# The second projection in a new order, its compressed layer turned round, and the branch of the block-selecting attention first behind the causal loop

**Trace summary.** How to read it: one execution, slowest core, us unless ns; L and a number is a source line. 1 busy time by engine, 2 the same in 40 slices (tenths; PEclk the granted TensorE clock), 3 DMA queues, 4 the chain that set the end, 5 groups by cost and what they waited for, 6 DMA issues and landing times.

```text
span 1036.9 us, 12453 instructions
## 1 busy us (share of the span) xinstructions
PE 991.1 (96%) x4844; PEld 799.4 (77%) x4844; DVE 578.7 (56%) x847; ACT 493.9 (48%) x681; POOL 5.7 (1%) x13
## 2 busy tenths in 40 slices
PE   7999999999999989999999989899898999999995
PEld 5777888888878768888888868777566788888884
DVE  5554765555374454765654464435964766645433
ACT  6654543443364663644443354514667355534331
POOL 0000000000000000000000010000000000000000
PEclk9999999999999999999999999958999999999998
DMA  9615545455445304554546493322232455555541
GB/s 324 211 64 188 198 170 194 179 186 186 180 162 202 123 1 148 178 193 174 199 165 221 162 337 118 117 82 86 84 112 89 159 172 193 167 194 187 193 171 41
DMA packets 25925, 168.78 MB, mean 163 GB/s; under 512 B 2792, under 2 KB 3798, under 8 KB 6679
## 3 DMA queue, kind: packets, MB, share of 16 engines
q1 hardware_dynamic: 24647, 163.57, 44.8%
q0 software_dynamic: 1232, 4.57, 1.2%
HBM read 167.05 MB, written 1.08 MB: 162 GB/s over the span
## 4 chain that ended last, share of the span: by engine, by line
PE 90%; DVE 5%; ACT 3%; issue 1%; DMA 1%; SPq 0%; DVEq 0%; ACTq 0%
PE ps L1317 76%; PE ps L1761 2%; PE ps L1418 1%; PE ps L1600 1%; PE ps L1773 1%; DVE w_lo L805 1%; DMA raw<-in_in 1%; PE ps L1837 1%; PE ps L1919 1%; PE ps L1848 1%; PE ps L1663 1%; PE ps L1867 1%; ACT xn L390 1%; PE ps L1483 1%; PE ps L1492 1%
## 5 line engine op out<-in xcount | busy, mean ns | idle before, releaser
L805 DVE TENSOR_TENSOR w_lo<-raw,w_hi 128x2048 fp32r<-128x2048 f32 (+1 forms) x150 | 342.0, 2286 | 213.8 <-ACT w_hi L381 213.7
L381 ACT ACTIVATE w_hi<-raw 128x2048 fp32r<-128x2048 f32 (+1 forms) x150 | 286.1, 1915 | 191.5 <-DMA raw<-in_down 43.6
L1317 PE MATMUL ps<-w_hi,a_hi 128*128 128x512 f32 (+1 forms) x768 | 243.3, 398 | 9.3 <-DVE w_lo L805 6.7
L1317 PE MATMUL ps<-w_lo,a_hi 128*128 128x512 f32 (+1 forms) x768 | 237.1, 390 | 0.0
L1317 PE MATMUL ps<-w_hi,a_lo 128*128 128x512 f32 (+1 forms) x768 | 236.4, 389 | 0.0
L1317 PEld LDWEIGHTS ps<-w_hi,a_hi 128*128 128x128 f32 x768 | 140.0, 190 | 40.4 <-DVE w_lo L805 7.8
L1317 PEld LDWEIGHTS ps<-w_lo,a_hi 128*128 128x128 f32 x768 | 144.8, 189 | 30.5
L1317 PEld LDWEIGHTS ps<-w_hi,a_lo 128*128 128x128 f32 x768 | 144.6, 189 | 30.6
L1317 PE MATMUL ps<-w_hi,h_hi 128*128 128x512 f32 x304 | 96.2, 397 | 0.0
L1317 PE MATMUL ps<-w_lo,h_hi 128*128 128x512 f32 x304 | 95.5, 395 | 0.0
L1317 PE MATMUL ps<-w_hi,h_lo 128*128 128x512 f32 x304 | 95.4, 395 | 0.0
(11 more groups left out here) (234 smaller groups left out, 821.2 us busy)
## 6 DMA issues: line engine op xcount, KB each, us to landing
raw<-in_a_gu SPq DMA_DIRECT2D x22, 1024.0 KB, 4.8
raw<-in_b_gu SPq DMA_DIRECT2D x22, 1024.0 KB, 4.8
raw<-in_up SPq DMA_DIRECT2D x16, 1024.0 KB, 4.8
raw<-in_down SPq DMA_DIRECT2D x16, 1024.0 KB, 4.8
raw<-in_a_down SPq DMA_DIRECT2D x11, 1024.0 KB, 4.8
raw<-in_b_down SPq DMA_DIRECT2D x11, 1024.0 KB, 4.8
raw<-in_front SPq DMA_DIRECT2D x8, 1024.0 KB, 4.9
raw<-in_gates SPq DMA_DIRECT2D x8, 1024.0 KB, 4.8
```

The source lines that it names most:

```text
L381: A_(ring(w_hi, us)[:, 0:n], ring(raw, us)[:, 0:n], ACT.Copy).then_inc(s_hi, 1)
L805: V.tensor_tensor(ring(w_lo, us)[:, 0:n], ring(raw, us)[:, 0:n], ring(w_hi, us)[:, 0:n].bitcast(fp32), ALU.subtract).then_inc(s_lo, 1)
L1317: ins = MM(ps[:, b + T, 0:wd], chT(parts[ap_], c, T), wp[wp_][:, off:off + wd], start=(c == first and pn == 0), stop=(c == last and pn == 2))
```

**Old kernel.**

| what | value |
|---|---|
| median of three runs | 1043.09 us (1042.76 to 1043.79) |
| profiled execution, its own time | 1038.9 us |
| its span, which the trace covers | 1036.9 us |
| mean granted TensorE clock | 0.977 |
| TensorE busy | 991.1 us, 96% of the span |
| VectorE busy | 578.7 us, 56% |
| ScalarE busy | 493.9 us, 48% |
| chain that ended last | PE 90%, DVE 5%, ACT 3% |
| one low part of a weight unit (VectorE, L805) | 2286 ns on average |
| one high part (ScalarE, L381) | 1915 ns on average |

**Reference program.**

```python
def compress_blocks(kv, pe, w1, w2):
    blk = kv[:, idx] + pe[None, None, :, None, :]
    blk = blk.transpose(0, 1, 3, 2, 4).reshape(B, n_c, G, CMP_BLOCK * D)
    return jax.nn.gelu(blk @ w1) @ w2

def dsa_mixer(q_a, k_a, v_a, q_i, k_i, w_i, table_a):
    s_h = jnp.einsum('bqhd,bsd->bqhs', qi, k_i).astype(jnp.float32)
    score = jnp.einsum('bqh,bqhs->bqs', wi, jax.nn.relu(s_h))
    score = jnp.where(causal[None], score, -jnp.inf)
    _, idx = lax.top_k(score, k_top)
    ...

def nsa_mixer(q, kc, vc, ks, vs, kw, vw, gates, ...):
    kc_cmp = compress_blocks(kc, pe_k, w1_k, w2_k)
    vc_cmp = compress_blocks(vc, pe_v, w1_v, w2_v)
    ...
    o = (gb[:, :, 0, :, :, None] * o_c + gb[:, :, 1, :, :, None] * o_s
         + gb[:, :, 2, :, :, None] * o_w)

def second_block(x, ...):
    h = rmsnorm_2(x, norm_mix[l])
    proj = h @ w_in[l]
    q_a, k_a, v_a, q_i, k_i, w_i, q_b, kv_b, g_b, g_br = jnp.split(proj, split_pts, axis=-1)
    o_a = dsa_mixer(...)
    o_b = nsa_mixer(...)
    gate_a, gate_b = jnp.split(g_br, 2, axis=-1)
    mix = (jax.nn.sigmoid(gate_a) * (o_a @ w_branch_a[l])
           + jax.nn.sigmoid(gate_b) * (o_b @ w_branch_b[l]))
    x = x + mix @ w_out[l]
    h = rmsnorm_2(x, norm_mlp[l])
    x = x + jnp.square(jax.nn.relu(h @ w_mlp_in[l])) @ w_mlp_out[l]
    return rmsnorm_2(x, norm_final)
```

**Patch.** The projection does blocks 2, 3 and 1 first, then the compressed layer and the rest, and block 0 (`front_a`) in pieces between the index products. The compressed layer keeps the tokens as the loaded operand (66 columns: high and low parts side by side) and streams 256 weight columns, both parts; a small product with two stacked identities adds the parts. Index products cover only the causal columns, in three banks. Four of the eight steps of the top search, and the causal mask, stand ahead of the loop. All eight gate units are multiplied in pieces in and ahead of the loop. Sigmoid and tanh of the small tensors are made from exponentials. The branch of the block-selecting attention is projected first behind the loop. The norm's iteration has two fewer steps on its chain, and the low part of the fourth front unit is made before the second norm. The last projection ends row tile by row tile, and the last norm runs by tile, its two halves on VectorE and ScalarE.

```diff
-        ("b_out", 4, 2, "dve"), ("b_gu", 22, 11, "dve"), ("b_down", 11, 2, "dve"), ("front", 8, 4, "act"),
-        ("front_rest", 1, 1, "act"), ("cmp", 2, 0, ""), ("gates", 8, 4, "act"), ("branch_a", 2, 2, "dve"),
-        ("branch_b", 2, 2, "dve"), ("out2", 4, 2, "dve"), ("up2", 16, 8, "act"), ("down2", 16, 2, "dve")]
+        ("b_out", 4, 2, "dve"), ("b_gu", 22, 11, "dve"), ("b_down", 11, 2, "dve"), ("front", 6, 3, "act"),
+        ("cmp_k", 1, 0, ""), ("front_rest", 1, 1, "act"), ("cmp_v", 1, 0, ""), ("front_a", 2, 1, "act"),
+        ("gates", 8, 4, "act"), ("branch_b", 2, 2, "dve"),
+        ("branch_a", 2, 2, "dve"), ("out2", 4, 2, "dve"), ("up2", 16, 8, "act"), ("down2", 16, 2, "dve")]
 U0, G0, EMPTIED_BY, PAIR = {}, {}, [], []
...
+        def both_halves(us):
+            return w_both[:, :].rearrange("p (z s n) -> p z s n", z=2, s=NRAW)[:, :, us % NRAW, :]
...
+            split_hi(U0["front"] + 3)
             act.wait_ge(s_fin, 1)
             squares("mix2", x_sb, 0)
             squares("mix2", x_sb, 1)
-            split_hi(U0["front"] + 3)
...
+            split_lo(U0["front"] + 3)
             link(inverse_rms("mix2"))
             V.tensor_tensor(rst["front"], rst["mix2"], rst["final1"], ALU.mult).then_inc(s_rst, 1)
-            for j in range(3, 8):
-                split_lo(U0["front"] + j)
-            split_lo(U0["front_rest"], n=8 * 192)
-            presplit("cmp")
...
-            def inverse_rms(name):
-                y = rst[name]
-                dve.wait_ge(s_ssq, NORM[name] + 1)
-                link(V.tensor_tensor(var, ssq[:, 0:2], ssq[:, 2:4], ALU.add))
-                link(V.tensor_scalar(var, var, 1.0 / D, EPS, ALU.mult, ALU.add))
-                link(V.tensor_scalar(t1.bitcast(i32), var.bitcast(i32), 1, None, ALU.logical_shift_right))
-                link(V.tensor_scalar(y.bitcast(i32), t1.bitcast(i32), -1.0, float(0x5F3759DF), ALU.mult, ALU.add))
+            def inverse_rms(name, tile=None):
+                at = slice(0, 2) if tile is None else slice(tile, tile + 1)
+                y, v, g, e = rst[name][:, at], var[:, at], t1[:, at], t2[:, at]
+                dve.wait_ge(s_ssq, NORM[name] + 1 + (tile or 0))
+                link(V.scalar_tensor_tensor(v, ssq[:, 0:2][:, at], EPS, ssq[:, 2:4][:, at], ALU.add, ALU.add))
+                link(V.tensor_scalar(y.bitcast(i32), v.bitcast(i32), -0.5, float(0x5F3759DF), ALU.mult, ALU.add))
+                link(V.scalar_tensor_tensor(g, v, -0.5, y, ALU.mult, ALU.mult))
                 for step in range(3):
-                    link(V.tensor_tensor(t1, y, y, ALU.mult))
-                    link(V.scalar_tensor_tensor(t1, t1, -0.5, var, ALU.mult, ALU.mult))
-                    ins = V.scalar_tensor_tensor(y, t1, 1.5, y, ALU.add, ALU.mult)
+                    link(V.tensor_tensor(e, g, y, ALU.mult))
+                    ins = V.scalar_tensor_tensor(y, e, 1.5, y, ALU.add, ALU.mult)
                     if step < 2:
-                        link(ins)
+                        ins.then_inc(s_dve, 1)
+                        chain[0] += 1
+                        link(V.scalar_tensor_tensor(g, e, 1.5, g, ALU.add, ALU.mult))
                 return ins
...
+            def top_found():
+                if replaced:
+                    dve.wait_ge(s_dve, replaced)
+                for T, (lo, hi) in enumerate(CAUSAL):
+                    ins = V.max(top8[:, 8 * T:8 * T + 8], sc[:, lo:hi])
+                return marked(ins)
+            def top_taken(found):
+                dve.wait_ge(s_dve, found)
+                for T, (lo, hi) in enumerate(CAUSAL):
+                    ins = V.match_replace(sc[:, lo:hi], top8[:, 8 * T:8 * T + 8], sc[:, lo:hi], TAKEN)
+                return marked(ins)
             dve.wait_ge(s_strip, 32)
+            dve.wait_ge(s_ac, 8)
+            for T, (lo, hi) in enumerate(CAUSAL):
+                ins = V.tensor_tensor(sc[:, lo:hi], sc[:, lo:hi], caus[:, 256 * T:256 * T + hi - lo], ALU.add)
+            ins.then_inc(s_cau, 1)
+            split_lo(U0["gates"] + 1)
+            dve.wait_ge(s_cau, 1)
+            for _k in range(TOPS_AHEAD // 2):
+                replaced = top_taken(top_found())
             dve.wait_ge(s_clg, 1)
...
+            for _k in range(TOPS_AHEAD // 2, TOPS_AHEAD):
+                replaced = top_taken(top_found())
...
-            add_to_x("down2", 16, 0)
-            add_to_x("down2", 16, 1)
-            link(inverse_rms("final2"))
-            final_rows("final2", xn, 2, s_fin)
+            dve.wait_ge(s_gfin, 32)
+            def last_add(T, nb):
+                dve.wait_ge(s_last, 2 + nb if T else 1)
+                v = tok(x_sb, D, T)[:, 512 * nb:512 * nb + 512]
+                V.tensor_tensor(v, v, bank(2 * PAIR[G0["down2"] + nb] + T), ALU.add).then_inc(s_xadd, 1)
+            def last_gamma(T, nb):
+                dve.wait_ge(s_xadd, 2 * T + nb + 1)
+                cols = slice(512 * nb, 512 * nb + 512)
+                V.tensor_tensor(tok(xn, D, T)[:, cols], tok(x_sb, D, T)[:, cols], gfin[:, cols], ALU.mult)\
+                    .then_inc(s_xg, 1)
+            def last_rows(T):
+                v = tok(xn, D, T)[:, 0:512]
+                inverse_rms("final2", T).then_inc(s_rst, 1)
+                dve.wait_ge(s_rst, NORM["final2"] + T + 1)
+                V.tensor_scalar(v, v, rst["final2"][:, T:T + 1], None, ALU.mult).then_inc(s_fin1, 1)
+            for T in range(2):
+                for nb in range(2):
+                    last_add(T, nb)
+                    last_gamma(T, nb)
+                last_rows(T)
...
-            for nb in range(2):
-                act.wait_ge(s_gdve, emptied(G0["down2"] + nb, "dve"))
-                squares("final2", x_sb, nb)
+            def last_squares(T):
+                for nb in range(2):
+                    act.wait_ge(s_xadd, 2 * T + nb + 1)
+                    ins = A_(tok(kvm, D, T)[:, 512 * nb:512 * nb + 512], tok(x_sb, D, T)[:, 512 * nb:512 * nb + 512],
+                             ACT.Square, scale=D ** -0.5, accum_out=ssq[:, 2 * nb + T:2 * nb + T + 1])
+                ins.then_inc(s_ssq, 1)
+            def last_rows(T):
+                act.wait_ge(s_rst, NORM["final2"] + T + 1)
+                act.wait_ge(s_xg, 2 * T + 2)
+                v = tok(xn, D, T)[:, 512:1024]
+                A_(v, v, ACT.Copy, scale=rst["final2"][:, T:T + 1]).then_inc(s_fin2, 1)
+            last_squares(0)
+            last_rows(0)
+            last_squares(1)
+            last_rows(1)
...
-                if last_j < n:
+                if by_tile:
+                    for j in (n - 2, n - 1):
+                        pe.wait_ge(s_lo, U0[name] + j + 1)
+                    for T in range(2):
+                        for nb in range(2):
+                            for j in (n - 2, n - 1):
+                                for k in range(2):
+                                    c = c0 + 2 * j + k
+                                    cols = slice(D * k + 512 * nb, D * k + 512 * nb + 512)
+                                    for pn, (ap_, wp_) in enumerate(PASSES):
+                                        ins = MM(bank(2 * PAIR[g + nb] + T), chT(parts[ap_], c, T),
+                                                 ring((w_hi, w_lo)[wp_], U0[name] + j)[:, cols], start=False,
+                                                 stop=(c == lim[1] and pn == 2))
+                            if T or nb:
+                                ins.then_inc(s_last, 1)
+                elif last_j < n:
...
+            def cmp_products(n):
+                us = U0[("cmp_k", "cmp_v")[n]]
+                pe.wait_ge(s_x2, n + 1)
+                pe.wait_ge(s_lo, us + 1)
+                if n:
+                    pe.wait_ge(s_acc, 1)
+                for j in range(16):
+                    at = 966 * n + 60 * j
+                    ins = MM(ps[0:66, 7, 256 * n:256 * n + 256].rearrange("p (z n) -> p z n", z=2), m_hi[:, at:at + 66],
+                             both_halves(us)[:, :, P * j:P * j + P], start=j == 0, stop=j == 15)
+                ins.then_inc(s_mm, 1)
+            def cmp_hidden():
+                pe.wait_ge(s_stk, 1)
+                pe.wait_ge(s_acc, 2)
+                for n in range(2):
+                    for z in range(2):
+                        ins = MM(bank(7, 30 * n, 30 * n + 30), acc[:, 256 * n + P * z:256 * n + P * z + P], stack,
+                                 start=z == 0, stop=z == 1)
+                ins.then_inc(s_hid, 1)
+            def index_products(h):
+                if h:
+                    pe.wait_ge(s_rl, h - 1)
+                for T, (lo, hi) in enumerate(CAUSAL):
+                    for q in (h, h + 1):
+                        r = slice(32 * (q % 4), 32 * (q % 4) + 32)
+                        c0 = S * (8 + q // 4) + P * T
+                        ins = MM(bank(INDEX_BANK[q % 3], lo, hi), TT[r, c0:c0 + P], TT[r, 11 * S:11 * S + hi - lo],
+                                 start=True, stop=True)
```

(207 more changed lines are left out.)

255 lines of the change are left out of this document (125 added, 130 removed).

**Estimate beforehand.** The prediction took TensorE, busy for 96% of the span, to bound the kernel. Savings of 3, 13.8, 6, 1.4, 2 and 2.5 us summed to 28.7 us less, about 1015 us, range 1003 to 1027 us.

**After the run.**

| | median of four runs | range |
|---|---|---|
| before | 1042.92 us | 1041.93 to 1043.79 |
| changed | 1006.74 us | 1003.97 to 1007.97 |

The account below looks back on a forecast made before the run.

Parts of the forecast that it names:

- The compressed layer: Turning 96 products of 30 columns (18.0 us) into 32 of 256: about 3.7 us plus 0.5 for stacking, 13.8 us less.
- The index products at full clock: Behind the compressed layer, at clock 0.50 with 2.1 of 12.3 us idle; 3.8 us needed at full clock, 6 us less.
- What held the clock: Dense projection pieces between the index products were to go with full clock there, within the 6 us counted for them.
- The front gap: TensorE idle for 4.3 of 18 us around the front projection's fourth weight unit; making its low half earlier saves 3 us.
- The first block of gates: The first gate block took 12.62 us against 11.21 for as many products later: 1.4 us less.
- the list of waits: TensorE idle time named: 4.3 us in the front projection, 2.1 us in the index products, 2.9 us behind the loop.
- What was feared: VectorE's splits, sums and top search crowd the stretch; at worst TensorE waits, clock stays 0.50, 1046 us; slower: chance 0.03.
- Branches, with the loop's end: Behind the loop TensorE idles for 2.9 of 15.4 us; with the ready branch first, 2 us less.
- Tail: Last addition and multiplication (1.23 and 1.28 us) halved, squares and a few norm steps leave: 2.5 us less.

**Why the prediction was right in direction and range, and short in size.**

The forecast was 1015 us, in a range of 1003 to 1027, from savings of 28.7 us; measured were 1006.74 us, 36.2 us less than before. The main cause is TensorE's clock. Between the first product of the second projection and the end of the causal loop, TensorE lost 18.8 us to half the clock before and 1.5 us after (busy time times the missing share of the clock): 17.3 of the 32.5 us which that stretch gave back. Idle time gave 10.2 us, and cheaper work at full clock 5.0. Over whole executions, span times (1 - clock) fell from 26 to 33 us in seven runs to 6 to 8 us in four.

- **The compressed layer.** The prediction put its turning at 13.8 us less, by half of a 512-column product's 0.234 us. It fell from 18.00 to 4.93 us, 13.1 less; the stacking cost 1.0 us where 0.5 was allowed. With the turned layer alone in the old kernel, the whole took 1028.6 us, also 13.8 less, but that equality is chance: two of the four pairs of index products gained too (8 products in 1.1 and 1.4 us in place of 2.0 and 2.6), and a new wait of 2.4 us took about as much back.
- **The index products at full clock.** The prediction counted 6 us, holding back some for waits on ReLU and sums. Their stretch had taken 12.3 us, two small products with it; now the index products take four times some 0.9 us, the two small ones 0.6, and one wait 0.2: about 8 less. The waits for which it held back did not come; between the pairs of index products stood the layer's second half and projection pieces. With the eight pieces moved behind the small products, two waits of 1.8 us each for a ReLU appeared and the clock fell to 0.50: 1014.7 us.
- **What held the clock.** The prediction had dense projection pieces between the small products do it. That is half of it. With the layer put back as 96 narrow products, in the changed order, the clock fell within the first 48, in which TensorE never idled, and the kernel took 1018.2 us. With the layer turned but the pieces moved behind, it fell too, behind the first of the two waits. Each part undone alone brought back 13.5 us of the clock's loss (narrow layer) or 11.0 us (pieces) in its profiled execution, more together than the 17.3 us won, so both are needed and their gains do not add up. By medians the kernels took 11.5 and 8.0 us longer.
- **The front gap.** This is TensorE's wait of 4.3 us for the low part of the projection's fourth weight unit; 3 us were to come back. It shrank to 0.9 us. Splitting the unit late again cost 3.4 us in the stretch (a wait of 3.0 us in place of 0.9, and a clock of 0.64 behind it); the 4.9 us by medians hold differences ahead of the stretch as well. The prediction counted idle time only: before, 5.30 us of products ran at 0.50 behind the gap, another 2.7 us.
- **The first block of gates.** Of its products, slow at the start, 1.4 us were to come back. They now start at full clock, but twelve gate products behind a new wait took 4.17 us where twelve at full clock took 2.76, as much again.
- **The step that failed: the list of waits.** The prediction let only the front gap, the index waits and the end of the loop go. It left out 3.5 us of waits around the turned queries and tokens (0.8, 2.0 and 0.7 us) and some 4.5 us in and just ahead of the loop (0.2 to 1.9 us each). None of them appears in the changed trace. It also left out the compressed logits, 3.60 us at half the clock and 1.89 us at full. With the clock behind the front gap that is some 12 us not counted. Single runs did not take them apart; they are read from the two traces, and what the earlier steps of the top search, the causal columns or the exponentials each did for them stays open.
- **What was feared.** VectorE's crowding was to cost time; it widened the range, but stood in the sum with nothing. It did so in one place: ahead of the second pair's logits TensorE waits 4.8 us for the first pair's masks and row maxima, and the clock is 0.68 for 5.3 us behind it, 1.7 us more. These 6.5 us hide about half of what was left out, so that the sum came as near as it did partly by luck. An order that spares this wait was not tried.
- **The ends.** Branches, with the loop's end: 2 us predicted; 1.6 came from the branches themselves, and two waits of 0.7 and 1.0 us at the loop's end are gone. Tail: 2.5 predicted, 2.4 measured (from the last product to the end of the span, 10.83 us before and 8.44 after).

The Trainium skill, "TensorE: Matmul & The Clock Gate", Part 1, says of the clock that "the default state is throttled, and activity releases the throttle". The traces agree for the long waits: behind 4.3 us and 4.8 us of idling the products ran at 0.50 and 0.68. They differ where TensorE was busy without a gap: 15.1 us of 30-column products were all busy and at 0.50. There the measurement decides, and a busy engine in the profile did not mean a full clock. Nor did a wait's length alone decide here: a wait of 2.0 us for the turned tokens left the clock at 1.00 in the kernel before the change, and one of 1.8 us, with the projection pieces moved behind, had 0.50 behind it.

**What to carry to other kernels.**

Read the granted clock beside the busy time: a TensorE that is 96% busy still lost 18.8 us to it, in a stretch that the profile's page marks only by a 5 and an 8 in its row of clocks. In this kernel many narrow products in a row cost twice, by their number and by the clock of what stood behind them; turning them so that the wide operand streams, and putting pieces of a large product between the small ones that can't be turned, were both needed. Count what such an order does for every wait in the stretch, not only for the ones that it was made for, and what new wait it makes.

**What the runs showed that was not expected.**

- The clock fell in the middle of gapless work. In the kernel before, TensorE was busy for 2.79 of 2.80 us at clock 1.00, and for 15.10 of 15.10 us at 0.50 right behind, with the same 30-column products throughout (windows of the kernel before, columns as above):

```profile
668.60:671.40 2.80, 2.79 (x26) 2.80 (x26) 1.06 (x1) 2.80 (x2) 0.00 (x0) 1.00 0.00 0
671.40:686.50 15.10, 15.10 (x73) 15.10 (x72) 3.44 (x2) 0.71 (x1) 0.00 (x0) 0.50 0.20 71
```

  With the narrow layer in the changed order, the 192-column products behind it paid: 24 of them took 5.25 us, against 2.66 us at full clock.
- The start-to-start time of those narrow products doubled with the clock, from 0.11 to 0.21 us, though their 30 columns are few. The records of their weight loads, 128 columns each, lengthened with it, from 0.19 to 0.33 us: the loading slowed with the clock as well.
- Behind a wait of 3.0 us for the fourth front unit the clock was 0.64 over 4.2 us; behind the wait of 0.9 us at the same place it stayed at 1.00.
- The clock's answer to the same waits differed from one execution to the next. Between 376 and 400 us, ahead of all that the experiments edit, TensorE was busy for 19.5 of 24 us in each of the six profiled executions. The clock was 1.00 there in three of them (the kernel before, the narrow layer, the pieces behind), 0.93 in two (the changed kernel, the layer turned alone) and 0.72 in one (the fourth unit late). By busy time times (1 - clock) that is up to 5.5 us which no edit made, so differences of a few us between executions need the clock of the untouched stretches beside them.
